# Two attention steps behind every second group of product matmuls

## The chip, the cores and the metric

The kernel runs on one core of one Trainium2 chip. The metric is the device time of one execution in microseconds (us), median of several runs. Five engines run their own instruction lists side by side and meet at semaphores: TensorE (PE in the rows, its weight loads PEld), VectorE (DVE), ScalarE (ACT), GpSimd (POOL) and SyncE (SP, which here only starts weight loads).

## The reference, cut to what matters

The program is a chain of two model blocks over 512 tokens of width 1024 in fp32: a gated MLP, a dilated attention, then twice a pair of feed-forward layers around an attention. The change touches the dilated attention alone:

```python
B_GROUPS = ((128, 1), (512, 4), (2048, 16))      # window, dilation
def dilated_attention_mixer(h, w_in, w_out, rel_table):
    z = h @ w_in                                 # (512, 1024) @ (1024, 10240)
    qkv = z[..., :B_QKV].reshape(bsz, s, B_N_GROUPS, 3, B_HEADS, B_HEAD_DIM)   # 3 groups, 16 heads of 64
    gate = z[..., B_QKV:]
    for gi, (window, dil) in enumerate(B_GROUPS):
        o, lse = dilated_window_group(q, k, v, ...)   # softmax(q k^T * scale + bias) v inside the window
    wts = softmax(lses over the 3 groups)
    y = (sum of wts * outs) * silu(gate)
    return y @ w_out
```

Two things happen for each of the 3 groups and each half of the heads: the projection `h @ w_in` for q, k and v, and the attention itself.

## The kernel before, in words

All large products run as three fp32r matmuls (`mm3`, line 504): each operand is split into a high and a low part, and high x high, high x low and low x high are added. Weights come in panels of 128 x 2048 floats, 1 MB each. SP loads a panel, ACT makes its high part (`w_high`, line 1025), DVE its low part (`w_low`, line 1381), TensorE waits for `w_low_ready`. Two buffers of each alternate.

The dilated attention has six parts, (group, half of the heads). While TensorE does the product of one part (its q, k and v, in `product_beside`, line 656), it also does the attention of the part before. A product takes two panels and four output banks (0 to 3), so eight groups of twelve matmuls; behind each group stands one call of `attend_slot` with the next slot number. q has slots 0 to 7, k 8 to 15, v 16 to 23. The last part's attention stands beside the two halves of the gate product, slots 0 to 7 and 8 to 15.

An attention is cut into N tasks, 16 for the first group of the reference, 8 for the two others. On TensorE (`attend_slot`, line 616) a slot s does up to three things:

- s even and s < N: scores of the tasks s and s+1 into banks 4 and 5 (line 631), after a wait for `masked` of task s-1;
- 2 <= s < N+2: four transposes of the probabilities of task s-2 into bank 6 (line 640), after waits for `exp_done` of that task and for `pt_copied` of the task before it, which says that ACT has copied bank 6 out;
- s odd and 5 <= s < N+4: the value products of the tasks s-5 and s-4 into bank 7 (line 652).

DVE (line 1453) adds the bias to the scores and takes the maximum, two tasks at an even slot, and copies bank 7 out at an odd one. ACT (line 1075) does in each slot first the copy of bank 6 (`b_pt`, line 1086, signals `pt_copied`), then the exponentials of task s (line 1090). Between the slots both have work of the product at places fixed by hand: ACT the copies of its banks (`keep`, line 1187) and `w_high`, DVE `w_low`. POOL loads the bias table of each part (line 1913) when the last mask of the part before is done; between the second and the third part it also rearranges the first group's outputs with 48 small DMAs (lines 1917 to 1925). After the last slot TensorE does the rest of the gate product and waits for DVE's weighting of the three groups (line 1672) before it transposes the sum (line 715).

The order on each engine is written out by hand; there is no planner.

Of the kernel before, what the change touches and what calls it, by code (L numbers as in the profile page):

```python
# [60 lines left out]
class Counts:  # L61
# [8 lines left out]
    def step(self, name, *labels, by=1):  # L70

        self.total[name] = self.total.get(name, 0) + by
        for label in labels or (None,):
            self.value[name, label] = self.total[name]
        return by

    def at(self, name, label=None):

        return self.known[name, label] if self.known else 1
# [113 lines left out]
def build(nc, A, out, scratch, ctx, counts):  # L193
# [309 lines left out]
    def _(pe):  # L503
        def mm3(o, lh, ll, rh, rl, start, stop):

            pe.matmul(o, lh, rh, start=start, stop=False, skip_group_check=True)  # L506
            pe.matmul(o, lh, rl, start=False, stop=False, skip_group_check=True)  # L507
            return pe.matmul(o, ll, rh, start=False, stop=stop, skip_group_check=True)  # L508
# [107 lines left out]
        def attend_slot(name, s):  # L616

            tasks, SBs, PTs = ATT[name]  # L620
            N = len(tasks)
            if s % 2 == 0 and s < N:
                if s == 0:
                    pe.wait_ge(sem["bk_read"], at("bk_read", (name[1], name[2], 3)))
                else:
                    pe.wait_ge(sem["masked"], at("masked", (name, s - 1)))
                count = len(tasks[s]["scores"])
                for e in range(count):
                    for m in (s, s + 1):
                        a, b, q, k = tasks[m]["scores"][e]  # L630
                        ins = pe.matmul(ps[4 + m % 2][:, a:b], q, k, start=True, stop=True)
                        if e == count - 1:
                            ins.then_inc(sem["scored"], step("scored", (name, m)))
            if 2 <= s < N + 2:
                m = s - 2
                pe.wait_ge(sem["exp_done"], at("exp_done", (name, m)))
                if m >= 1:
                    pe.wait_ge(sem["pt_copied"], at("pt_copied", (name, m - 1)))
                for i, (a, w) in enumerate(tasks[m]["turns"]):
                    ins = pe.transpose(ps[6][0:w, i * P:(i + 1) * P], SBs[m % 4][:, a:a + w], ident[:])  # L640
                ins.then_inc(sem["p_turned"], step("p_turned", (name, m)))
            if s % 2 and 5 <= s < N + 4:
                if s == 5:
                    pe.wait_ge(sem["bv_read"], at("bv_read", (name[1], name[2], 3)))
                else:
                    pe.wait_ge(sem["o_read"], at("o_read", (name, s - 6)))
                for m in (s - 5, s - 4):
                    pe.wait_ge(sem["pt_copied"], at("pt_copied", (name, m)))
                    for c, parts in tasks[m]["values"]:
                        o = 256 * (m % 2) + c  # L650
                        for i, (K, a, v) in enumerate(parts):
                            ins = pe.matmul(ps[7][:, o:o + 64], PTs[m % 4][0:K, a:a + P], v,
                                            start=i == 0, stop=i == len(parts) - 1)
                    ins.then_inc(sem["weighted"], step("weighted", (name, m)))

        def product_beside(name, jobs, free, attention, slot):


            gs = ids[name]
            for i, g in enumerate(gs):  # L660
                pe.wait_ge(sem["w_low_ready"], at("w_low_ready", g))
                for j, (o, operands) in enumerate(jobs):
                    if i == 0:
                        free(j)
                    for kk in range(4):
                        ins = mm3(o, *operands(kk, i * 4 + kk, WH[g % 2], WL[g % 2]), i == 0 and kk == 0, i == 1 and kk == 3)
                    labels = ([("acc", name, j)] if i else []) + ([("panel", g)] if j == len(jobs) - 1 else [])
                    if labels:
                        ins.then_inc(sem["product_done"], step("product_done", *labels))
                    attend_slot(attention, slot)  # L670
                    slot += 1

        def attend_pairs(name):
# [151 lines left out]
        for g, hf in ((0, 1), (1, 0), (1, 1), (2, 0), (2, 1)):  # L825
            f = (g, hf)
            product_beside(("b", g, hf, "q"), b_jobs(g, "q"),
                           lambda j: pe.wait_ge(sem["bv_read"], at("bv_read", (*prev, j))), ("b", *prev), 0)
            product_beside(("b", g, hf, "k"), b_jobs(g, "k"),
                           lambda j: pe.wait_ge(sem["bq_read"], at("bq_read", (*f, j))), ("b", *prev), 8)  # L830
            product_beside(("b", g, hf, "v"), b_jobs(g, "v"),
                           lambda j: pe.wait_ge(sem["bk_read"], at("bk_read", (*f, j))), ("b", *prev), 16)
            prev = f
# [154 lines left out]
        for t in range(TT + 1):  # L988
# [6 lines left out]
            if t >= 1:  # L995
                m = t - 1
# [1051 lines left out]
```

## Time and profile before

| | |
|---|---|
| median of 3 runs | 3235.55 us (3233.75 to 3237.65) |
| the profiled execution's own time | 3238.14 us |
| its span, first to last instruction | 3236.4 us |
| TensorE matmul busy | 3023.9 us (93%) |
| TensorE weight load busy | 2506.7 us (77%) |
| DVE busy | 1291.7 us (40%) |
| ACT busy | 1050.4 us (32%) |
| POOL busy | 134.4 us (4%) |
| granted TensorE clock, mean | 0.972 of full speed |

The profile is one execution recorded by the hardware. Busy shares are means over stages; matmuls are pipelined and their ends are modelled, so intervals between starts tell more than durations. In the rows, PE is matmul, PEld weight load, L640 is line 640 of the kernel. `out<-in` are the program's names without buffer numbers, so `bank` is any of the eight PSUM banks. `[1.09 <-PE bank L640]` behind an instruction says how long its engine had stood idle and what released it. A granted clock of 1.00 is 2.4 GHz, of 0.50 it is 1.2 GHz.

### The profile page before, as it was taken

The numbers are of one execution on the slowest core, as the hardware profiler recorded it, in microseconds if no ns is written. First come the engines' busy times: TensorE is split into PE (matmuls) and PEld (weight loads), VectorE is DVE, ScalarE is ACT, GpSimd is POOL, SyncE is SP. The second block draws the span as 40 slices with busy tenths as digits, with TensorE's granted clock in tenths as the row PEclk, the third lists the DMA queues.
The fourth block names the chain that finished last, engine by engine and source line by source line (L and its number), as shares of the span: only waits on it lengthen the run. The fifth ranks groups of instructions, "written<-read, shape, count | busy, mean of one in ns | idle before, by whom it ended". The sixth has DMA issues, their size and how long they took to land.

```text
span 3236.4 us, 36099 instructions
## 1 busy us (share of the span) xinstructions
PE 3023.9 (93%) x15234; PEld 2506.7 (77%) x15234; DVE 1291.7 (40%) x1839; ACT 1050.4 (32%) x1809; POOL 134.4 (4%) x210
## 2 busy tenths in 40 slices
PE   8999989989998799998798999989999878889998
PEld 6888778878888688887667888788888754678886
DVE  3463334323235523325555332332331558552324
ACT  3323234433444222312652222122221237422221
POOL 1000010030000000001000000100000100000000
PEclk9999999999999899999999999999999979999999
DMA  5332222232222133232202232422222410023221
GB/s 191 131 104 92 93 90 70 88 86 73 84 75 69 56 102 103 91 104 67 73 14 91 91 103 93 132 92 92 91 92 103 109 44 1 27 80 103 92 103 65
DMA packets 135008, 280.03 MB, mean 87 GB/s; under 512 B 20378, under 2 KB 33098, under 8 KB 134720
## 3 DMA queue, kind: packets, MB, share of 16 engines
q1 hardware_dynamic: 125232, 247.17, 23.4%
q0 software_dynamic: 9616, 30.57, 3.2%
q8 instruction: 120, 1.97, 0.2%
q14 instruction: 40, 0.33, 0.0%
HBM read 271.30 MB, written 4.25 MB: 85 GB/s over the span
## 4 chain that ended last, share of the span: by engine, by line
PE 54%; DVE 9%; ACT 2%; issue 2%; POOL 1%; DVEq 0%; POOLq 0%; ACTq 0%
PE bank L506 16%; PE bank L508 16%; PE bank L507 16%; PE bank L684 1%; PE bank L703 1%; DVE w_low L1381 1%; DVE small L1419 1%; DVE row L1417 1%; DVE x_rows L1439 1%; POOL small L1860 1%; PE bank L692 1%; PE bank L522 1%; DVE n_p L1510 1%; PE bank L524 1%; PE bank L525 1%
## 5 line engine op out<-in xcount | busy, mean ns | idle before, releaser
L1381 DVE TENSOR_TENSOR w_low<-raw,w_high 128x2048 fp32r<-128x2048 f32 x235 | 532.8, 2267 | 1382.0 <-ACT w_high L1025 1375.4
L506 PE MATMUL bank<-xt_high,w_high 128*128 128x512 f32 (+1 forms) x2060 | 809.2, 393 | 3.8 <-DVE w_low L1381 3.3
L1025 ACT ACTIVATE w_high<-raw 128x2048 fp32r<-128x2048 f32 x235 | 443.6, 1888 | 1118.4 <-PE bank L508 1048.8
L508 PE MATMUL bank<-xt_high,w_low 128*128 128x512 f32 (+1 forms) x2060 | 803.2, 390 | 0.0
L507 PE MATMUL bank<-xt_low,w_high 128*128 128x512 f32 (+1 forms) x2060 | 802.7, 390 | 0.0
L506 PEld LDWEIGHTS bank<-xt_high,w_high 128*128 128x128 f32 (+1 forms) x2060 | 386.8, 188 | 84.2 <-DVE w_low L1381 3.9
L508 PEld LDWEIGHTS bank<-xt_high,w_low 128*128 128x128 f32 (+1 forms) x2060 | 386.6, 188 | 82.1
L507 PEld LDWEIGHTS bank<-xt_low,w_high 128*128 128x128 f32 (+1 forms) x2060 | 387.0, 188 | 79.6
L506 PE MATMUL bank<-w_high,hidden_high 128*128 128x512 f32 x704 | 275.5, 391 | 9.8 <-DVE w_low L1381 6.7
L507 PE MATMUL bank<-w_low,hidden_high 128*128 128x512 f32 x704 | 274.1, 389 | 0.0
L508 PE MATMUL bank<-w_high,hidden_low 128*128 128x512 f32 x704 | 274.0, 389 | 0.0
L506 PE MATMUL bank<-w_high,xt_high 128*128 128x512 f32 (+2 forms) x464 | 179.8, 387 | 2.8 <-DVE w_low L1381 1.4
L507 PE MATMUL bank<-w_low,xt_high 128*128 128x512 f32 (+2 forms) x464 | 176.0, 379 | 0.0
L508 PE MATMUL bank<-w_high,xt_low 128*128 128x512 f32 (+2 forms) x464 | 175.9, 379 | 0.0
L506 PEld LDWEIGHTS bank<-w_high,hidden_high 128*128 128x128 f32 x704 | 132.2, 188 | 40.4 <-DVE w_low L1381 8.4
L508 PEld LDWEIGHTS bank<-w_high,hidden_low 128*128 128x128 f32 x704 | 132.2, 188 | 27.6
L507 PEld LDWEIGHTS bank<-w_low,hidden_high 128*128 128x128 f32 x704 | 132.2, 188 | 27.0
L506 PEld LDWEIGHTS bank<-w_high,xt_high 128*128 128x128 f32 x464 | 112.4, 242 | 11.7 <-issue 2.1
L507 PEld LDWEIGHTS bank<-w_low,xt_high 128*128 128x128 f32 x464 | 112.8, 243 | 7.2
L508 PEld LDWEIGHTS bank<-w_high,xt_low 128*128 128x128 f32 x464 | 112.3, 242 | 7.5
L1690 DVE TENSOR_TENSOR gate_rows<-bank,gate_rows 128x512 f32<-128x512 f32 x88 | 60.7, 690 | 115.2 <-PE bank L508 115.2
L1860 POOL TENSOR_SCALAR small<-small 128x1 f32<-128x1 f32 (+1 forms) x43 | 34.0, 790 | 1726.1 <-DVE small L1420 1602.2
(312 smaller groups left out, 3496.1 us busy)
## 6 DMA issues: line engine op xcount, KB each, us to landing
raw<-in_ffn_w_gu SPq DMA_DIRECT2D x80, 1024.0 KB, 5.2
raw<-in_ffn_w_down SPq DMA_DIRECT2D x44, 1024.0 KB, 5.0
raw<-in_b_w_in SPq DMA_DIRECT2D x40, 1024.0 KB, 5.1
raw<-in_a_w_in SPq DMA_DIRECT2D x24, 1024.0 KB, 5.1
raw<-in_a_w_out SPq DMA_DIRECT2D x8, 1024.0 KB, 5.0
raw<-in_ffn_w_gu SPq DMA_DIRECT2D x16, 512.0 KB, 4.5
raw<-in_w_out SPq DMA_DIRECT2D x5, 1024.0 KB, 5.0
raw<-in_w_mem_kv SPq DMA_DIRECT2D x4, 1024.0 KB, 5.3
```

The costliest lines, as they stand in the source:

```text
L506: pe.matmul(o, lh, rh, start=start, stop=False, skip_group_check=True)
L507: pe.matmul(o, lh, rl, start=False, stop=False, skip_group_check=True)
L508: return pe.matmul(o, ll, rh, start=False, stop=stop, skip_group_check=True)
L522: pe.matmul(o[:, cols], lh, rh[:, cols], start=a == 0 and kk == 0, stop=False, skip_group_check=True)
L524: pe.matmul(o[:, cols], lh, rl[:, cols], start=False, stop=False, skip_group_check=True)
L525: ins = pe.matmul(o[:, cols], ll, rh[:, cols], start=False, stop=False, skip_group_check=True)
L684: pe.matmul(ps[n % 4][:, lo:hi], q, k, start=True, stop=True).then_inc(sem["scored"], step("scored", (name, n)))
L692: ins = pe.transpose(ps[4 + m % 2][0:w, i * P:(i + 1) * P], SBs[m % 6][:, c:c + w], ident[:])
L1025: act.activation(WH[n % 2][:, 0:w], RAW[n % 2][:, 0:w], ACT.Copy).then_inc(sem["w_high_ready"], step("w_high_ready", n))
L1381: dve.tensor_tensor(WL[n % 2][:, 0:w], RAW[n % 2][:, 0:w], WH[n % 2][:, 0:w].bitcast(F32), ALU.subtract).then_inc(sem["w_low_ready"], step ...
L1690: dve.tensor_tensor(G[:, j, :], ps[bank + j][:], G[:, j, :], ALU.mult).then_inc(sem["up_read"], step("up_read", (f, c, j)))
L1860: link(pool.tensor_scalar(RM[:, 0:n], ss, scale, eps, ALU.mult, ALU.add))
```

## The change

In `product_beside` the call of `attend_slot` behind an even slot's group is left out, and behind an odd slot's group both the even and the odd step are called, in that order. Each call of `product_beside` starts at an even slot and has eight groups, so every step is still issued, and in the same order among the steps. No other engine's code changes.

```diff
@@ -667,7 +667,9 @@
                     labels = ([("acc", name, j)] if i else []) + ([("panel", g)] if j == len(jobs) - 1 else [])
                     if labels:
                         ins.then_inc(sem["product_done"], step("product_done", *labels))
-                    attend_slot(attention, slot)
+                    if slot % 2:
+                        for m in (slot - 1, slot):
+                            attend_slot(attention, m)
                     slot += 1
 
         def attend_pairs(name):
```

## Rows read from the trace of the kernel before

**Rows 1.** Busy time by stretch: stretch, length, busy (instructions), clock, DMA share, GB/s.
```profile
505.00:1031.00 526.00, 513.31 (x2754) 449.58 (x2754) 178.95 (x253) 224.09 (x552) 34.67 (x56) 0.99 0.24 78
2700.00:2750.00 50.00, 41.76 (x344) 24.42 (x342) 42.62 (x158) 36.50 (x114) 0.00 (x0) 1.00 0.01 1
```

**Rows 2.** Order of time, 725 to 733 us: start, us, instruction, idle before.
```profile
725.32 2.25 PE L631 MATMUL bank<-b_k_t,b_q_t 64*128 64x128 f32 x16 [12.69 <-DVE b_p L1472]
...
728.27 0.77 PE L506 MATMUL bank<-xt_high,w_high 128*128 128x512 f32 x1
...
729.69 0.47 PE L506 MATMUL bank<-xt_high,w_high 128*128 128x512 f32 x1
...
731.85 0.60 PE L640 MATMUL bank<-ident,b_p 128*128 128x128 f32 x4
...
732.49 0.60 ACT L1086 ACTIVATE b_pt<-bank 128x512 f32<-128x512 f32 x1 [1.70 <-PE bank L640]
```

**Rows 3.** Order of time, TensorE alone, one pair of steps.
```profile
745.63 2.25 PE L631 MATMUL bank<-b_k_t,b_q_t 64*128 64x128 f32 x16
747.80 0.66 PE L640 MATMUL bank<-ident,b_p 128*128 128x128 f32 x4
748.22 0.47 PE L506 MATMUL bank<-xt_high,w_high 128*128 128x512 f32 x1
...
751.07 0.60 PE L640 MATMUL bank<-ident,b_p 128*128 128x128 f32 x4
...
751.50 1.90 PE L652 MATMUL bank<-b_v_rows,b_pt 128*128 128x64 f32 x16
...
753.21 0.48 PE L506 MATMUL bank<-xt_high,w_high 128*128 128x512 f32 x1
```

**Rows 4.** Order of time, DVE and ACT beside the same pair.
```profile
747.97 0.69 DVE L1472 SCALAR_TENSOR_TENSOR b_p<-bank,b_bias 128x512 f32<-128x512 f32 x1 [4.30 <-PE bank L631]
...
748.50 0.60 ACT L1086 ACTIVATE b_pt<-bank 128x512 f32<-128x512 f32 x1 [2.17 <-PE bank L640]
...
748.70 0.69 DVE L1475 TENSOR_REDUCE b_negmax<-b_p 128x4 f32<-128x512 f32 x1
...
753.77 1.91 ACT L1025 ACTIVATE w_high<-raw 128x2048 fp32r<-128x2048 f32 x1
...
755.72 2.29 DVE L1381 TENSOR_TENSOR w_low<-raw,w_high 128x2048 fp32r<-128x2048 f32 x1 [1.52 <-ACT w_high L1025]
```

**Rows 5.** Order of time, last attention of the kernel (attend_pairs), ACT and TensorE.
```profile
2666.78 0.47 ACT L1112 ACTIVATE n_pt<-bank 128x384 f32<-128x384 f32 x1
...
2667.39 0.63 PE L692 MATMUL bank<-ident,n_p 128*128 128x128 f32 x4 [0.59 <-ACT n_pt L1112]
2667.95 0.33 PE L703 MATMUL bank<-n_pt,nsa_v_rows 128*64 128x128 f32 x2
```

**Rows 6.** By tile, whole run: count, duration in ns min/median/max, first and last start.
```profile
L1086 ACT ACTIVATE b_pt<-bank x64: 577/598/606, 519.1 to 1021.2; 128x512 f32<-128x512 f32 x64
...
L1090 ACT ACTIVATE b_p<-b_p,b_negmax x128: 384/390/405, 724.7 to 1014.3; 128x128 f32<-128x128 f32 x128
```

**Rows 7.** Order of time: 33 product matmuls in a row; a strided group between transposes.
```profile
771.53 0.39 PE L506 MATMUL bank<-xt_high,w_high 128*128 128x512 f32 x1
...
779.01 0.39 PE L506 MATMUL bank<-xt_high,w_high 128*128 128x512 f32 x1
...
988.99 0.60 PE L506 MATMUL bank<-w_high,xt_high 128*128 128x512 f32 x1
...
992.03 0.60 PE L640 MATMUL bank<-ident,b_p 128*128 128x128 f32 x4
```

**Rows 8.** Busy time by stretch around the long wait, columns as in rows 1.
```profile
712.00:724.00 12.00, 0.63 (x3) 0.19 (x1) 0.71 (x2) 0.00 (x0) 5.51 (x10) 0.67 0.40 95
724.00:728.00 4.00, 2.68 (x19) 2.46 (x20) 2.35 (x4) 3.20 (x16) 0.00 (x0) 0.50 0.00 0
```

**Rows 9.** Order of time, TensorE at the end of the stage.
```profile
1059.00 3.22 PE L715 MATMUL bank<-ident,b_o 128*128 128x128 f32 x14 [17.13 <-DVE b_o L1672]
```

## The prediction

> **What bounds the kernel now.** I read the page first (engine totals and the forty slices), then busy time by stretch, then the instructions of the stretch that the change touches, in order of time. The page shows TensorE busy for 93% of the span. The changed loop runs from 505 to 1031 us, and there it is busy for 513.3 of 526 us at a granted clock of 0.99 [rows 1]. The missing 12.7 us are one wait, for a mask of DVE [rows 2]. So in this stretch TensorE is the bound: whatever makes its own order stall goes straight into the time, and DVE (179 us) and ACT (224 us) have room.
>
> The order of time shows the pair of steps that the change regroups [rows 3]. S is the scores of two tasks, T the four transposes of one task, V the value products of two tasks, G a group of twelve product matmuls. Starts give: S 745.63 to 747.80 = 2.17; T 0.42; G 748.22 to 751.07 = 2.85; T 0.43; V 751.50 to 753.21 = 1.71. Before, the order is S T G T V G. After, it is G G S T T V, since the even step gets no group behind it.
>
> **Part 1: the two transposes now touch in one bank.** Both T write bank 6, and the second must wait for `pt_copied` of the first (line 638), ACT's copy out of that bank. Before, G lies between and covers it. The copy starts 0.70 after the first T starts (747.80 to 748.50) and takes 0.60 [rows 4]. The way back from ACT to TensorE shows in the other attention, where a transpose waits for the same kind of copy: it ends at 2666.78 + 0.47 = 2667.25 and the transposes start at 2667.39, so 0.14 [rows 5]. From one T to the next that is 0.70 + 0.60 + 0.14 = 1.44 us; the first T's own issue, 0.42, was paid already, so 1.02 us are new. There are 64 such copies, one a task [rows 6]. Tasks per attention are 16, 16, 8, 8, 8, 8, and each attention's transposes fill whole pairs (slots 2 to N+1), so 32 pairs pay: 32 x 1.02 = +32.6 us. Bounds: another copy starts 0.64 after its T (731.85 to 732.49 [rows 2]), copies take 0.58 to 0.61 [rows 6], a T's issue 0.42 or 0.43; that is 0.93 to 1.03 each, 30 to 33, and I allow 34.
>
> What is queued behind the waiting T on TensorE: its transposes, V, and the next two groups; DVE's `o_read` copies wait for V, and nobody else is short of them. A release that comes late is possible if ACT is not free for the copy. ACT's chain behind one S: DVE's mask and maximum (0.69 each, starting 0.17 after S [rows 4]), four exponentials (4 x 0.39 [rows 6]), a copy (0.60), four more, at most one copy of a product's bank, as large as the first (0.60), and one w_high (1.91). That ends 0.2 + 1.4 + 1.6 + 0.6 + 1.6 + 0.6 + 1.9 = 7.9 us after S. The next first T comes 1.44 + 0.56 + 1.71 + 5.6 + 2.2 = 11.5 us after it. So ACT has been idle for 3.6 us when the copy is asked for, and I add nothing; if the whole w_high stood in front of it, 1.9 us a time (below, the second rival).
>
> **Part 2: V behind a transpose that had to wait.** With a full queue V starts 0.43 after T [rows 3]; after the waiting transposes of the other attention it was 2667.39 to 2667.95 = 0.56 [rows 5]. I take +0.13 for the 26 pairs that have both, +3.4 us, and 0.06 for the 6 pairs whose T is followed by a group, +0.4. Bounds 0 and 0.3 a pair: 0 to 8.
>
> **Part 3: fewer changes between kinds of matmul.** G between two transposes takes 2.85 [rows 3]; groups in a row take (779.01 - 771.53) / 33 x 12 = 2.72, so 0.13 goes. Where the tokens are strided (the v and gate products, 5 of the 32 pairs) a group between transposes takes 992.03 - 988.99 = 3.04 [rows 7], so as much as 0.32 may go. I take 0.13 for all, -4.2 us; bounds 0 and 27 x 0.13 + 5 x 0.32 = -5.1. Pairs without a transpose only move S or V and change nothing.
>
> **Part 4: the long wait gets one more group under it.** The third attention's first mask waits for its bias, and TensorE stands at step 2 until 725.32, for 12.69 us [rows 2]. By the code the chain to it starts at the last V of the attention before (POOL waits for DVE's `o_read`, lines 1917 to 1925), a step in an odd slot, which keeps its place; so the chain shifts with TensorE. After the change step 2 comes one group later, so that group runs inside the wait. Before, it ran behind the wait, from 728.27 to 731.85: 3.58 us, long because the clock had fallen to 0.67 and then 0.50 [rows 2, 8]. In the new order the next group may meet that low clock instead and give back what a slow start costs: three matmuls 1.42 (728.27 to 729.69) where a quarter of a group is 0.68, and 0.73 in the group as a whole (3.58 against 2.85), so up to 1.4 us. I take -3.0, bounds -3.6 and -2.2.
>
> **What else moves, at nothing.** An even step issues S and T only, no DMA; no step passes anything on the queues of SP or POOL. `masked` of an attention's last task comes one group (2.8 us) later, and POOL's bias load behind it is due ten groups later in the long attentions, sixteen in the short. The weight panels: by the chain above w_high comes 6.0 us behind S, 2.3 behind the end of V; now it starts 0.56 behind it (753.77 against 753.21), so it is some 2 us later. The w_low made from it ends at 755.72 + 2.29 = 758.01 [rows 4], and TensorE has four groups (11 us) from 753.21 before it needs that panel, so 6 us are in hand. If that cover were gone, TensorE would wait for the difference at each panel. The stage's end is safe too: the DVE chain for which TensorE then stands 17.13 us starts behind the last V, again an odd slot [rows 9], so it moves by what TensorE lost and hides none of it.
>
> A rule speaks for the change. In the rows the granted clock is 0.99 in this stretch with the groups apart [rows 1]. The Trainium skill (Perfetto Trace Analysis, Matmul Optimizations) asks for matmuls executed back to back in batches, since the engine scales with use. By it, two groups in a row would gain; by the rows only the 4.2 us of part 3 are to be had.
>
> **Sum.** 32.6 + 3.8 - 4.2 - 3.0 = +29.2, from ends of 30 + 0 - 5.1 - 3.6 = +21 and 34 + 8 + 0 - 2.2 = +40. The profiled execution took 3238.14 us (span 3236.4, 1.7 around it), which gives 3267; that execution is 2.6 above the median of the runs, 3235.55, and on the median the forecast is 3265 us.
>
> **The rivals.**
> 1. Faster: the second transpose does not wait, because ACT's copy is out before it is due. Then parts 1 and 2 fall and -4.2 - 3.0 remain: 3228. It decides at the release: the wait would have to be under 7.2 / 32 = 0.22 us a pair for the change not to lose. For it: ACT has the room to be there at once. Against: the copy ends 1.30 after T starts, T's issue 0.42. 2%.
> 2. ACT comes late to the copy in the pairs behind a w_high, two or so in each attention: 12 x 1.9 = 23 more, 3288. The 3.6 us of slack would have to be gone. For it: ACT's order is fixed by hand and panels arrive by DMA. 9%.
> 3. The clock falls. After the 12.7 us wait it was granted 0.50 and three matmuls of a group took 1.42 [rows 2, 8], a whole group at that rate 5.7 and so 2.8 more than now; one a pair is 90 us, 3355. Against: in the last attention of the kernel TensorE stands idle for 8 of 50 us in pieces and the clock is 1.00 [rows 1]. 3%. The Trainium skill (TensorE: Matmul & The Clock Gate, "What's actually happening") says that the slow clock is the default and that activity releases it, which would make each new wait suspect; the trace shows the fall at its long wait and not at short ones.
> 4. The wait is there but half hidden, because busy TensorE in these rows is modelled and had room: +13, 3249. 5%.
> 5. The change does nothing to the order: not possible here, as each call starts at slot 0, 8 or 16 and has eight groups, so every step is still issued. At most a small term cancels: within 0.2%, 1%.
>
> **How the numbers follow.** The forecast itself has 80%, with its own range of 3256 to 3275. To hold 8 in 10 over all cases I reach from 3251, towards the fourth rival, to 3282, towards the second. A change under 0.2% (6.5 us) cannot be told from none. The first rival is faster, a part of the fourth and the fifth give no change, all else is slower: 0.02, 0.03, 0.95.
>
> **What would show it.** Right: in this stretch a wait of TensorE for ACT's copy (line 640 released by line 1086), some 32 times 0.6 to 1.1 us; 1.44 from a first T to its second; the long wait near 10 instead of 12.7; busy matmuls unchanged in number; the stretch 29 us longer and nothing outside it. Wrong: second transposes that start 0.4 behind the first (rival 1); copies that start later than 0.7 behind T because an exponential or w_high runs (rival 2); a granted clock under 0.95 in the stretch (rival 3); TensorE waiting for w_low, which no case here holds.

## The result, and the profile after

| | before | after |
|---|---|---|
| median | 3234.65 us (runs beside the change) | 3261.57 us (3261.2 to 3262.05) |
| profiled execution, its span | 3238.14, 3236.4 us | 3261.21, 3259.4 us |
| TensorE matmul busy | 3023.9 us | 3025.0 us |
| granted clock, mean | 0.972 | 0.974 |

The change makes the kernel slower: ratio 1.0082, 95% interval 1.0064 to 1.0099, so +26.9 us where +29.2 was forecast. The forecast of 3265 us is 3.4 us above the median; 0.9 of these are its base, 3235.55 us, which was taken from three runs of before.

First the waits of TensorE in the stage, from 500 to 1090 us of the changed kernel. Columns: who waited, what released it, us in total, times, the longest. (The changed kernel's lines stand two further down than before behind line 667: 1086 is now 1088, 1472 is 1474, 1672 is 1674.)

```profile
PE bank L640 <- ACT b_pt L1088: 24.9, 32, 0.8
PE bank L717 <- DVE b_o L1674: 17.1, 1, 17.1
PE bank L631 <- DVE b_p L1474: 9.6, 1, 9.6
```

The first line is new: 32 waits of transposes for ACT's copy of bank 6, as many as there are pairs. The second is the wait of [rows 9], unchanged. The third is the long wait of [rows 2], 3.1 us shorter. The same pair of steps as in [rows 3], in order of time:

```profile
750.17 2.24 PE L631 MATMUL bank<-b_k_t,b_q_t 64*128 64x128 f32 x16
...
752.35 0.66 PE L640 MATMUL bank<-ident,b_p 128*128 128x128 f32 x4
...
753.04 0.60 ACT L1088 ACTIVATE b_pt<-bank 128x512 f32<-128x512 f32 x1 [4.74 <-PE bank L640]
...
753.79 0.63 PE L640 MATMUL bank<-ident,b_p 128*128 128x128 f32 x4 [0.78 <-ACT b_pt L1088]
...
754.25 1.90 PE L652 MATMUL bank<-b_v_rows,b_pt 128*128 128x64 f32 x16
...
755.96 0.48 PE L506 MATMUL bank<-xt_high,w_high 128*128 128x512 f32 x1
...
761.61 2.25 PE L631 MATMUL bank<-b_k_t,b_q_t 64*128 64x128 f32 x16
```

The order is now S T T V G G. From T to T it is 753.79 - 752.35 = 1.44 us. The row's 0.78 is less than the 1.02 that are lost, since the idle time is counted from the modelled end of the first T (0.66 long) and the next instruction could have started 0.42 behind its start. That is a trap of the list of waits: 32 x 0.24 = 7.7 us of the new stall stand as busy time. The stretch shows it too:

```profile
505.00:1057.00 552.00, 517.54 (x2751) 449.89 (x2750) 180.41 (x253) 221.34 (x552) 34.91 (x56) 0.99 0.23 73
```

Against [rows 1], the stretch is 26 us longer, idle time grew by 21.8 (34.5 against 12.7) and busy time by 4.2, with no matmul added.

The length of the whole stage is taken from the end of its first group to the transposes that end it, which are the row of [rows 9] and its answer. Before, the scores behind the first group start at 511.03; after, they stand behind the second group, one group of 2.72 later, so 2.72 is taken off. The order of time before:

```profile
511.03 0.92 PE L631 MATMUL bank<-b_k_t,b_q_t 64*128 64x192 f32 x8
```

And after:

```profile
512.65 0.92 PE L631 MATMUL bank<-b_k_t,b_q_t 64*128 64x192 f32 x8
...
1084.84 6.50 PE L717 MATMUL bank<-ident,b_o 128*128 128x128 f32 x32 [17.14 <-DVE b_o L1674]
```

Before: 1059.00 - 511.03 = 547.97. After: 1084.84 - 509.93 = 574.91. The stage alone is 26.94 us longer, all of the difference of the medians. (The two profiled executions differ by 23.1 only: outside the stage, where no code was changed, that of before took 3.9 us more than the other, and its time is 3.5 us above the median of the runs here.) This length is called the stage below.

### The profile page after: what moved, and what is told of

Its sections match the earlier page's. It is cut to its first block, busy times and chain, and to the rows that moved or that the text cites. A ratio compares the mean times of both kernels' runs of the same rounds, so it can differ in the third digit from the quotient of the medians.

```text
span 3259.4 us, 36099 instructions
## 1 busy us (share of the span) xinstructions
PE 3025.0 (93%) x15234; PEld 2504.8 (77%) x15234; DVE 1293.2 (40%) x1839; ACT 1048.1 (32%) x1809; POOL 134.7 (4%) x210
## 4 chain that ended last, share of the span: by engine, by line
PE 54%; DVE 9%; ACT 2%; issue 2%; POOL 1%; DVEq 0%; POOLq 0%; ACTq 0%
PE bank L506 16%; PE bank L507 16%; PE bank L508 16%; PE bank L686 1%; PE bank L705 1%; DVE w_low L1383 1%; DVE small L1421 1%; DVE row L1419 1%; DVE x_rows L1441 1%; PE bank L694 1%; POOL small L1862 1%; PE bank L522 1%; PE bank L524 1%; DVE n_p L1512 1%; PE bank L525 1%
## 5 line engine op out<-in xcount | busy, mean ns | idle before, releaser
L506 PEld LDWEIGHTS bank<-w_high,xt_high 128*128 128x128 f32 x464 | 111.7, 241 | 11.4 <-issue 2.1
```

## The experiments

The theory was that of the prediction: the loss is the second T's wait for the copy of bank 6, and what grouping gives back is small. The rivals that could give the same time: that it is the scores, moved one group later, whose exponentials or panels come late; that two groups in a row or the granted clock are at work; that the one long wait carries a part. All results together, each against runs of the kernel before on the same chip; the stage, of one execution each, against the 547.97 us of before:

| run | order of a pair | median | ratio (95%) | against before | stage |
|---|---|---|---|---|---|
| the change | G G S T T V | 3261.57 | 1.0082 (1.0064 to 1.0099) | +26.9 | +26.9 |
| e1 | G T G S T V | 3243.19 | 1.0024 (1.0014 to 1.0035) | +9.4 | +7.8 |
| e2 | G S G T T V | 3265.67 | 1.0099 (1.0084 to 1.0114) | +31.9 | +31.8 |
| e3 | G G T S T V | 3237.24 | 1.0007 (0.9997 to 1.0016) | +3.5 | +0.7 |
| e4 | the change, one more read | 3272.08 | 1.0117 (1.0102 to 1.0132) | +38.3 | +37.3 |
| e9 | the change, three more reads | 3302.55 | 1.0208 (1.0193 to 1.0223) | +67.8 | +64.8 |
| e5 | before, bias first | 3219.50 | 0.9956 (0.9940 to 0.9973) | -16.0 | -13.8 |
| e6 | the change, bias first | 3250.36 | 1.0047 (1.0032 to 1.0062) | +14.9 | +15.3 |
| e7 | e3, bias first | 3223.03 | 0.9963 (0.9950 to 0.9976) | -12.5 | -13.6 |
| e8 | e7, one ACT copy later | 3220.44 | 0.9955 (0.9938 to 0.9972) | -14.3 | -16.4 |

In e1, e2, e3, e7 and e8 `attend_slot` of TensorE takes one more argument, `kinds`, which says which of S, T and V it does; nothing else in it changes.

### e1: the scores alone move

```diff
-                    attend_slot(attention, slot)
+                    if slot % 2:
+                        attend_slot(attention, slot - 1, "S")
+                        attend_slot(attention, slot)
+                    else:
+                        attend_slot(attention, slot, "T")
```

> Only the scores of the even step move behind the odd group; its transposes stay behind the even group, so the two transposes of a pair keep a group between them (T G S T V G). Theory A (the loss is the second transpose waiting for the copy out of bank 6): no wait of TensorE for that copy, and the group under the long wait remains, so about 2 us under the kernel before, 3232. Theory B (the loss is that scores, masks and exponentials come a group later and whatever hangs on them is late): most of the loss stays, 3255 to 3262, with TensorE waiting for exponentials or panels.

Measured: +9.4, where the theory had a small gain. The pairs' waits for the copy between the two T are gone, but others are there. TensorE's waits from 500 to 1090 us:

```profile
PE bank L640 <- ACT b_p L1094: 13.8, 3, 13.2
...
PE bank L640 <- ACT b_pt L1090: 2.8, 5, 1.4
```

The long wait now stands at a T, for the exponentials that follow the same mask, and is 13.2 instead of 12.7. In the short attentions a T waits 0.30 for its exponentials, and in the last attention one T waits 1.36 for ACT's copy (the four other waits for the copy are of 0.22 to 0.43). In order of time, TensorE:

```profile
815.26 0.65 PE L640 MATMUL bank<-ident,b_p 128*128 128x128 f32 x4 [0.30 <-ACT b_p L1094]
...
1018.25 0.63 PE L640 MATMUL bank<-ident,b_p 128*128 128x128 f32 x4 [1.36 <-ACT b_pt L1090]
```

Busy time by stretch right behind that T, with a granted clock (third number from the right) of 0.67:

```profile
1020.00:1025.00 5.00, 5.00 (x20) 4.49 (x19) 2.18 (x8) 4.39 (x12) 0.00 (x0) 0.67 0.00 0
```

So a later S does cost something where its T stays near. The rows place 1.1 + 2.8 of waits and about 1.7 of clock, 5.6 of the stage's 7.8; the other 2 us were not placed. In the change itself two groups lie between S and the T that needs its exponentials, and its list of waits has none of them.

### e2: the transposes alone move

```diff
-                    attend_slot(attention, slot)
+                    if slot % 2:
+                        attend_slot(attention, slot - 1, "T")
+                        attend_slot(attention, slot)
+                    else:
+                        attend_slot(attention, slot, "S")
```

> Only the transposes of the even step move behind the odd group; the scores stay behind the even group (S G T T V G). Theory A: 32 waits of about 1.03 us for the copy, nothing gained at the long wait, so 33 above the kernel before less 0 to 3 for switches: 3265 to 3268, slower than the change itself. Theory B: scores are on time again, so as before, 3235.

Measured: +31.9, as the theory had it. The scores stay where they were and the whole loss is there, with the very same line of waits, and a long wait that is hardly shorter than before. TensorE's waits from 500 to 1090 us:

```profile
PE bank L640 <- ACT b_pt L1090: 24.9, 32, 0.8
PE bank L631 <- DVE b_p L1476: 12.1, 1, 12.1
```

The loss is 5.0 us larger than the change's. This order saves nothing by two groups in a row and puts no group under the long wait; what each of the two gave the change is read below. With T not right behind S, the next T starts 1.37 behind it (761.05 and 762.42 in its order of time).

### e3: the scores between the transposes

```diff
-                    attend_slot(attention, slot)
+                    if slot % 2:
+                        attend_slot(attention, slot - 1, "T")
+                        scored = slot - 1 < len(ATT[attention][0])
+                        if scored:
+                            attend_slot(attention, slot - 1, "S")
+                        attend_slot(attention, slot, "T" if scored else "V")
+                        attend_slot(attention, slot, "V" if scored else "T")
```

> As the change, but the work behind an odd group is ordered first transpose, scores, second transpose, values (G G T S T V); where a pair has no scores the values stand between the transposes. Theory A: the copy (1.37 us after the first transpose starts) is hidden under scores (2.2 us, 1.1 in the first two attentions) or values (1.7), so about 32 us less than the change: 3228 to 3231, under the kernel before by the switches and the group under the long wait. Theory B: scores are as late as in the change, 3260.

Measured: no difference from before at 95%; a gain was expected. Groups still stand two by two, but between the two T lies S, or V where there are no scores left (order of time, TensorE):

```profile
735.01 0.60 PE L640 MATMUL bank<-ident,b_p 128*128 128x128 f32 x4
735.53 2.25 PE L631 MATMUL bank<-b_k_t,b_q_t 64*128 64x128 f32 x16
737.71 0.66 PE L640 MATMUL bank<-ident,b_p 128*128 128x128 f32 x4
738.20 1.90 PE L652 MATMUL bank<-b_v_rows,b_pt 128*128 128x64 f32 x16
```

T waits for nothing here (in the whole stage only two T wait, once 10.8 us, which is the long wait, and once 1.36), and from pair to pair (735.53 to 746.00) it is 10.47 us, against 11.44 in the change. That settles the main point: with the copy covered, two groups in a row cost nothing. They gain nothing to speak of either, as 10.50 before shows. What else was missing from the expected gain stands in the last attention, where the order meets the same obstacle as in e1. The waiting T, the V behind it (3.25 us where it took 1.90 above), and the stretch of 1010 to 1016 us (its granted clock is the third number from the right), come from the order of time and from busy time by stretch. First the order of time:

```profile
1009.49 0.63 PE L640 MATMUL bank<-ident,b_p 128*128 128x128 f32 x4 [1.36 <-ACT b_pt L1092]
...
1009.96 3.25 PE L652 MATMUL bank<-b_v_rows,b_pt 128*128 128x64 f32 x16
```

And busy time of that stretch:

```profile
1010.00:1016.00 6.00, 6.00 (x25) 5.44 (x24) 2.88 (x10) 5.63 (x19) 0.00 (x0) 0.52 0.00 0
```

ACT's gate copy of output bank 2 waits for the last scores (line 1222 before) and stands ahead of the copy of bank 6.

### e4 and e9: a longer copy

One more read of a quarter of bank 6 into a spare tile ahead of each copy (e4), and three reads of the whole bank, in quarters and a half (e9). Both are made from the changed kernel; the result of the reads is not used.

```diff
+                act.activation(bX[:], ps[6][:, 0:P], ACT.Copy)
                 act.activation(PTs[m % 4][:, 0:w], ps[6][:, 0:w], ACT.Copy).then_inc(...)
```

For e9 the first line above has two more below it:

```diff
+                act.activation(bY[:], ps[6][:, P:3 * P], ACT.Copy)
+                act.activation(small[:, 320:448], ps[6][:, 3 * P:4 * P], ACT.Copy)
```

> The change, with one more read of 128 columns of bank 6 into a spare tile by ACT ahead of each copy, so that the copy is later by some 0.3 us. Theory A: each of the 32 waits grows by that, 1.44 from one transpose to the next becomes 1.7 to 1.8, so 8 to 11 us more than the change, 3270 to 3273. If the wait were not what costs: no more than 1 us over the change.

> The change with three more reads of bank 6 by ACT (512 columns in all) ahead of each copy, so that each of the 32 waits grows by some 0.8 us over the change's. Waits alone: 25 us over the change, 3285 to 3290. If waits of that length also let the clock fall, as the wait of 1.36 us in the last attention did in another order, each pair loses 2 to 4 us more, 3330 to 3400, with a granted clock clearly under 0.9 in the stretch.

Measured: e4 +11.4 over the change and e9 +40.9 over it, both more than the longer copies account for. One pair of T in the order of time, in e4:

```profile
756.48 0.66 PE L641 MATMUL bank<-ident,b_p 128*128 128x128 f32 x4
...
758.09 0.63 PE L641 MATMUL bank<-ident,b_p 128*128 128x128 f32 x4 [0.95 <-ACT b_pt L1090]
```

The same in e9:

```profile
853.54 0.66 PE L642 MATMUL bank<-ident,b_p 128*128 128x128 f32 x4
855.59 0.63 PE L642 MATMUL bank<-ident,b_p 128*128 128x128 f32 x4 [1.39 <-ACT b_pt L1093]
```

From T to T it is 1.61 and 2.05 instead of 1.44. That is 32 x 0.17 = 5.4 and 32 x 0.61 = 19.5 us: the wait follows the copy's length at full price, as it must where nothing covers it. e4's total is inside its forecast, 3270 to 3273, but by luck: the wait grew by 0.17 and not by 0.3, and the clock made up for it. e9 lies between its two forecasts. The rest, 6 and 21 us (5 and 18 by the stage), goes with the granted clock. Busy time of the 60 us around the long wait, of the stretch from 780 to 870 us and of the next, in the change:

```profile
720.00:780.00 60.00, 47.33 (x260) 39.27 (x260) 17.90 (x25) 22.73 (x78) 12.10 (x22) 0.89 0.27 86
780.00:870.00 90.00, 86.89 (x448) 76.32 (x447) 27.33 (x30) 35.08 (x90) 0.88 (x1) 1.00 0.23 77
870.00:960.00 90.00, 86.89 (x448) 76.32 (x447) 27.33 (x30) 35.08 (x90) 0.88 (x1) 1.00 0.23 76
```

The same stretches in e4, and a short one out of the last of them:

```profile
720.00:780.00 60.00, 46.80 (x252) 38.54 (x250) 19.04 (x23) 25.50 (x87) 15.72 (x29) 0.89 0.27 76
780.00:870.00 90.00, 87.16 (x437) 76.41 (x437) 26.67 (x30) 35.27 (x95) 0.88 (x1) 0.98 0.23 75
870.00:960.00 90.00, 86.21 (x431) 76.02 (x430) 25.71 (x30) 33.88 (x94) 0.88 (x1) 0.96 0.22 73
942.00:948.00 6.00, 6.00 (x25) 5.52 (x24) 1.52 (x4) 3.82 (x18) 0.00 (x0) 0.50 0.34 133
```

And in e9:

```profile
720.00:780.00 60.00, 47.47 (x235) 40.40 (x233) 14.25 (x17) 21.45 (x73) 25.22 (x48) 0.86 0.35 98
780.00:870.00 90.00, 84.43 (x419) 74.46 (x418) 27.33 (x30) 38.61 (x112) 0.89 (x1) 0.96 0.23 77
870.00:960.00 90.00, 85.82 (x420) 75.36 (x419) 24.07 (x25) 34.00 (x91) 0.88 (x1) 0.96 0.20 65
```

An estimate from such rows, each stretch's length by what its clock lacks to 1.00, less the same for the change: e4 90 x 0.02 + 90 x 0.04 = 5.4 us (around the long wait it lacks as much as the change); e9 60 x 0.03 + 180 x 0.04 = 9 us, and with 0.98 from 505 to 720 and 0.95 from 960 to 1090 us some 20 over its stage. Both are of the size of the rest; the clocks are rounded, so no closer claim is made. The 0.96 are means. Read in stretches of 2 us, e4's clock is 1.00 from 505 to 1079 us but for the long wait and two falls, each behind one of the 32 waits (the T at 839.16 and at 941.50); e9 has eight such falls.

### e5 and e6: the long wait taken away

The bias of the third attention is loaded ahead of the 48 rearranging DMAs of POOL, in the kernel before (e5) and in the change (e6).

```diff
-                if (g, hf) == (0, 1):
+                if (g, hf) == (1, 0):
```

> The kernel before, with POOL loading the third attention's bias ahead of the 48 rearranging DMAs instead of behind them. The long wait of 12.7 us should go, and the slow clock behind it (0.7 us on a group): about 13 us less, 3221 to 3223. If the rearranging itself becomes what the outputs wait for, less: 3228 or so.

> The change, with the same earlier bias load. The group under the long wait is then worth nothing in either order, so the loss against the kernel with the early bias alone should be the waits less the switches, 32.3 + 1 - 4 = 29, some 2 more than the change lost: 3250 to 3252. If that group were worth what the prediction took (3.0), 30; if nothing, 27.

Measured: -16.0 and +14.9 against before, -13.8 and +15.3 in the stage; some 13 less was forecast for e5, and 3250 to 3252 us for e6. The long wait is in neither list of waits; e6's begins with the same line as the change's, 32 waits of together 24.9 us for the copy.

Between these two kernels the change costs 15.3 + 13.8 = 29.1 us of the stage, between the two with the long wait 26.9. So the group that moves under the long wait is worth 2.2 us in the stage (3.9 by the medians, whose intervals are wider than the difference). e5 is faster than both kernels of this case by more than the measurement's uncertainty, and owes nothing to the change.

### e7 and e8: the best order with the early bias, and without its obstacle

e7 is e3 with e5's edit. e8 puts ACT's step 6 of the last attention ahead of the gate copy:

```diff
             if j == 2:
+                attend_slot(last, 4 + j)
                 act.wait_ge(sem["scored"], at("scored", (last, len(ATT[last][0]) - 1)))
             act.activation(bG[:, j, 0:512], ps[j][:], ACT.Copy).then_inc(...)
-            attend_slot(last, 4 + j)
+            if j != 2:
+                attend_slot(last, 4 + j)
```

> The order first transpose, scores, second transpose, values, with the early bias load. No wait for the copy and no long wait: the gain of both, 3217 to 3219, the fastest of these. If the early bias load hides nothing or the outputs wait for the rearranging, 3225 or more.

> The order first transpose, scores, second transpose, values with the early bias load, and in the last attention ACT does the copy of bank 6 of slot 6 ahead of the gate product's copy that waits for the last scores, not behind it. If the last attention loses by that one wait of 1.36 us and by the slow clock behind it (granted 0.52 from 1010 to 1016 us), both go: 4 to 5 us less than without the edit, 3218 to 3219, about equal to the early bias load alone. If the slow clock came from the order on TensorE and not from the wait, 1.4 less at most, 3221 to 3222.

Measured: -12.5 and -14.3. e7 was expected to be the fastest of all and is behind e5 (3223.03 against 3219.50). In e7 a T of the last attention waits 1.36 us, and the granted clock behind it is 0.85 and then 0.90. In e8 that wait is in no list and the clock stays. The order of time in e7:

```profile
998.03 0.63 PE L640 MATMUL bank<-ident,b_p 128*128 128x128 f32 x4 [1.36 <-ACT b_pt L1092]
```

Busy time by stretch around it in e7:

```profile
996.00:1002.00 6.00, 4.64 (x30) 4.12 (x29) 4.06 (x11) 4.87 (x19) 0.00 (x0) 0.85 0.00 0
1002.00:1010.00 8.00, 8.00 (x45) 7.55 (x45) 2.66 (x4) 3.02 (x5) 0.00 (x0) 0.90 0.25 86
```

And in e8, around the same T:

```profile
1000.00:1010.00 10.00, 10.00 (x57) 9.93 (x56) 4.92 (x11) 8.02 (x15) 1.16 (x1) 1.00 0.27 92
1010.00:1016.00 6.00, 6.00 (x35) 5.96 (x35) 1.95 (x3) 2.22 (x2) 6.00 (x4) 1.00 0.06 24
```

The stage gains 2.8 by the moved copy, less than expected; e8's stage is the shortest of all, 2.6 below e5's. The medians of e5 and e8 do not differ by what can be told apart. So the grouping, with every wait of its own removed, and the moved copy together are worth at most those 2.6 us of one execution each, and by the medians nothing.

## Why the prediction was right, and where it missed

**Part 1, the second T behind the copy: right.** 1.02 a pair was forecast. It is 1.44 - 0.42 = 1.02 in the 26 pairs whose first T stands right behind scores (but for one at the low clock, see part 4). In the 6 last pairs of the attentions T stands behind a group. There it is 774.34 - 772.96 = 1.38, with the shorter start of the copy that [rows 2] had shown; but such a T's own issue is shorter too, 756.42 - 756.07 = 0.35 before, so 1.03 are new. The order of time before, in such a pair:

```profile
756.07 0.60 PE L640 MATMUL bank<-ident,b_p 128*128 128x128 f32 x4
756.42 0.48 PE L506 MATMUL bank<-xt_high,w_high 128*128 128x512 f32 x1
```

And after:

```profile
772.96 0.60 PE L640 MATMUL bank<-ident,b_p 128*128 128x128 f32 x4
774.34 0.63 PE L640 MATMUL bank<-ident,b_p 128*128 128x128 f32 x4 [0.78 <-ACT b_pt L1088]
```

26 x 1.02 + 6 x 1.03 = 32.7, against 32.6. The three pieces, start of the copy, copy, and way back, came from three places of the trace of before and fitted at 753.04 - 752.35 = 0.69, 0.60 and 0.15. e2 shows the wait without the rest, e3 the rest without the wait.

**Part 2, V behind a waited T: the term that was mis-sized.** 0.56 was taken from the other attention [rows 5]; here it is 754.25 - 753.79 = 0.46, so 0.03 a pair instead of 0.13. Where a group follows T it is 834.74 - 834.36 = 0.38 against 0.35 or 0.36, so 0.03 as well, not 0.06: 32 x 0.03 = 1.0 us, not 3.8. The V of the row used has another shape (128*64 128x128, here 128*128 128x64). The rows of this very stage, 0.43 with a full queue [rows 3], would have been nearer. This is the clearest miss, 2.8 us.

**Part 3, fewer changes: right.** A pair took 10.50 before (scores at 735.13 and 745.63) and takes 761.61 - 750.17 = 11.44, so +0.94. 1.02 + 0.03 - 0.94 leaves 0.11 saved, with the rounding of all these starts in it. The groups themselves can be read. Before, the first took 2.85 [rows 3] and the second, between V and the next S, 745.63 - 742.69 = 2.94:

```profile
742.69 0.48 PE L506 MATMUL bank<-xt_high,w_high 128*128 128x512 f32 x1
```

The two in a row take 761.61 - 755.96 = 5.65, so 0.14 are saved here, and 0.13 as the mean over such pairs, which is the forecast. In the strided pairs a pair takes 1033.35 - 1021.63 = 11.72 against 1006.38 - 995.51 = 10.87 (starts of scores), so 0.20 are saved, inside the 0.13 to 0.32 that were given. 27 x 0.13 + 5 x 0.20 = 4.5 us, against 4.2. The rule of the Trainium skill that was weighed there (Perfetto Trace Analysis, Matmul Optimizations: matmuls back to back in batches) came out as the rows had it. The granted clock was 1.00 in the pairs before and is 1.00 after, so the batch gave no clock, only these 4.5 us. Another rule of the Trainium skill bears on the loss (Perfetto Trace Analysis, Optimizing Tensor Performance, Matmuls): independent groups should rotate through PSUM banks, so that the copy of one overlaps the next group. The trace agrees: two uses of bank 6 in a row cost 1.02 us, and e3, with work on banks 4 and 5, or 7, between them, costs none of it.

**Part 4, the group under the long wait: at the weak end of its bounds.** -3.0 was taken, from -3.6 to -2.2; 26.9 - 29.1 = -2.2 is what e6 and e5 leave. The doubt that the prediction put at that end held. The steps and groups behind the wait meet the low clock now, as the order of time after shows:

```profile
738.53 2.25 PE L631 MATMUL bank<-b_k_t,b_q_t 64*128 64x128 f32 x16 [9.55 <-DVE b_p L1474]
740.71 1.12 PE L640 MATMUL bank<-ident,b_p 128*128 128x128 f32 x4
742.61 1.09 PE L640 MATMUL bank<-ident,b_p 128*128 128x128 f32 x4 [0.78 <-ACT b_pt L1088]
743.35 0.78 PE L506 MATMUL bank<-xt_high,w_high 128*128 128x512 f32 x1
...
744.77 0.63 PE L506 MATMUL bank<-xt_high,w_high 128*128 128x512 f32 x1
```

Three matmuls take 744.77 - 743.35 = 1.42, as before [rows 2]: the slow start is given back, and more than that. From T to T it is 742.61 - 740.71 = 1.90 instead of 1.44, from the second T to its group 0.74 instead of 0.38, and the two groups take 750.17 - 743.35 = 6.82 instead of 5.65: the low clock costs 2.0 us here. Before it cost 1.1, 0.73 in the group and 0.35 in the T ahead of it, which took 728.27 - 727.50 = 0.77 instead of 0.42:

```profile
727.50 1.11 PE L640 MATMUL bank<-ident,b_p 128*128 128x128 f32 x4
```

The long wait is 12.69 - 9.55 = 3.1 shorter, and 0.9 of that is lost again to the low clock, which leaves the same 2.2.

**Sum.** 32.7 + 1.0 - 4.5 = 29.2, against the 29.1 between e5 and e6, where there is no long wait. With part 4, 29.2 - 2.2 = 27.0, against the stage's 26.94. The forecast's 29.2 had 2.8 too much in part 2 and 0.1 too little in part 1, and counted 0.8 too much gain in part 4 and 0.3 too little in part 3: 29.2 - 2.8 + 0.1 + 0.8 - 0.3 = 27.0. The errors partly offset each other; part 2 is the one that shows in the total.

**At nothing: held.** The list of waits has no weight panel and no late exponential in it, and the wait at the stage's end is 17.1 as before.

**The rivals.** The first, no wait, is out by the 32 waits. The second, a late ACT, is out as the copies start 0.69 behind T; e1 shows that ACT does come late where S and T stand near. The third, a falling clock, is not in the change (1.00 in the stretches above), but it was not far off: where the wait is 0.17 longer (e4), the means are already 0.98 and 0.96, at a price of some 6 us and not the 90 of the rival. The fourth, half the cost, is out by the 1.44.

## What to carry to other kernels

Before two small steps are put next to each other, look for the buffer that both write: if one bank is emptied by another engine between them, the whole round trip (start of the copy, copy, way back) is exposed, and it can be summed from pieces that the trace already shows. Put work on another bank between them, as e3 does, before asking what batching gains. The list of waits counts from the modelled end of an instruction, so price a stall by starts, and look first at the one long wait of a stage: here moving one DMA ahead of 48 others gave 16 us (13.8 in the stage), more than any order of the steps.

## What was not expected of the hardware

One wait of 1.36 us among transposes, scores and values was followed by a granted clock of 0.52 over six us in e3, 0.67 over five in e1, and 0.85 and 0.90 in e7; where it was removed (e8) it was 1.00. In the change, the 32 waits of 0.78 us leave it at 1.00 everywhere but around the long wait. With waits of 0.95 (e4) two of the 32, with waits of 1.39 (e9) eight were followed by a fall to 0.50 (1.2 GHz) for some us, and the other waits of the same length were not. So one more tenth of a us of waiting can cost more than itself, and how often the fall comes has to be read from the trace. What decides which wait it follows was not settled by these runs.
